# Weights of a two-layer decoder trunk laid out in HBM as the program loads them: one contiguous block a load

## What was changed

The host lays all weights out before the launch, in the order in which the program loads them. `parts_of_layer_a` cuts a_w_in and a_w_out into stacks of units, `parts_of_layer_b` cuts b_w_in, w_kv and b_w_out into one stack of 44. In each unit the bytes of a partition lie together (16 KB in the second layer, 8 KB for the units of 1 MB and 4 KB for those of 0.5 MB in the first), and the partitions follow one another. The loads then name a unit by its number. Same bytes go to the same places in the same order; the waits are the same. `raw_lr` becomes 128 pieces of 512 B.

```diff
+def rows_first(w):
+    k, c = w.shape[0] // P, w.shape[1]
+    return w.reshape(k, P, c).transpose(1, 0, 2)
...
+def parts_of_layer_b(w_in, w_kv, w_out):
+    import numpy as np
+    b, s, o, e = (rows_first(w) for w in (w_in, w_kv, w_out, np.ascontiguousarray(w_kv[:, 0:DI].T)))
+    parts = []
+    for u in range(UNITS):
...
+        parts.append(t.reshape(P, 2 * UE))
+    return np.stack(parts)
...
-        def half_unit(col, u):
-            return (w_a[:, KHALF * u:KHALF * (u + 1), col:col + DV], KHALF, DV, G_A + KHALF * u)
+        def half_unit(i, u):
+            return (a_vz[2 * i + u], KHALF, DV, G_A + KHALF * u)
 
         def qk_a(h, i):
-            return (w_a[:, :, h * P + i * GH * P:h * P + i * GH * P + P], KC, P, G_A)
+            return (a_qk[h + GH * i], KC, P, G_A)
 
         def out_unit(h, u):
-            return (o_a[:, 4 * h + 2 * u:4 * h + 2 * u + 2, :], 2, DM, G_OUT + 2 * u)
+            return (a_out[2 * h + u], 2, DM, G_OUT + 2 * u)
...
-                sp.dma_start(unit_view(raw[slot], unit), unit[0]).then_inc(raw_full[slot], 16)
+                sp.dma_start(raw[slot][:, 0:unit[1] * unit[2]], unit[0]).then_inc(raw_full[slot], 16)
...
-                    sp.dma_start(raw_lr[:, :, :], w_a[:, :, LRCOL:LRCOL + RANK]).then_inc(lr_in, 16)
+                    sp.dma_start(arena[:, 9536:9664], a_lr).then_inc(lr_in, 16)
...
-                sp.dma_start(slot_view(u), big_unit(u)).then_inc(w_in[PLACE[u]], 16)
+                sp.dma_start(ring[PLACE[u]], b_parts[u]).then_inc(w_in[PLACE[u]], 16)
```

More of the change, by code:

```diff
@@ L232, in staged, with parts_of_layer_a, trunk @@
     return n % 2, STAGED[n - 2][1:] if n >= 2 else None
-def trunk(nc, x, a_w_in, w_gate_up, a_w_out, wk0, w_kv, b_w_in, b_w_out, gains, final_norm, consts, core_consts, out):
+def rows_first(w):
+    k, c = w.shape[0] // P, w.shape[1]
+    return w.reshape(k, P, c).transpose(1, 0, 2)
+def parts_of_layer_a(w_in, w_out):
+    import numpy as np
+    w, o = rows_first(w_in), rows_first(w_out)
+    qk = np.stack([w[:, :, c:c + P] for c in range(0, DM, P)]).reshape(2 * GH, P, KC * P)
+    vz = np.stack([w[:, KHALF * u:KHALF * (u + 1), c:c + DV] for c in range(DM, LRCOL, DV) for u in range(2)])
+    lr = w[:, :, LRCOL:LRCOL + RANK].reshape(P, KC * RANK)
+    return qk, vz.reshape(4 * GH, P, UE), lr, np.stack([o[:, 2 * i:2 * i + 2, :] for i in range(2 * GH)]).reshape(2 * GH, P, UE)
+def parts_of_layer_b(w_in, w_kv, w_out):
+    import numpy as np
+    b, s, o, e = (rows_first(w) for w in (w_in, w_kv, w_out, np.ascontiguousarray(w_kv[:, 0:DI].T)))
+    parts = []
+    for u in range(UNITS):
+        n, i = u - u % 4, u % 4
+        pair_col = 512 * (i // 2) + (DI // 2) * (i % 2)
+        if n in (U_Q0, U_Q1, U_Q2, U_Z):
+            col = DI * {U_Q0: 0, U_Q1: 1, U_Q2: 2, U_Z: GROUPS}[n] + pair_col
+            t = b[:, :, col:col + 512]
+        elif n == U_WK:
+            t = e[:, :, 256 * i:256 * (i + 1)]
+        elif n == U_OUT:
+            h = (0, HH, 4, HH + 4)[i]
+            t = o[:, h:h + 4, :]
+        else:
+            col = DI * {U_K1: 1, U_K2: 2, U_V0: GROUPS, U_V1: GROUPS + 1, U_V2: GROUPS + 2}[n]
+            col += 512 * i if n in (U_K1, U_V1) else pair_col
+            t = s[:, :, col:col + 512]
+        parts.append(t.reshape(P, 2 * UE))
+    return np.stack(parts)
+def trunk(nc, x, a_qk, a_vz, a_lr, w_gate_up, a_out, b_parts, gains, final_norm, consts, core_consts, out):
     ctx = ExitStack()
@@ L392, in trunk @@
             sem(n) for n in ("x2_done", "ss_done", "root", "xf_done", "y_done", "out_done"))
[L394 to L398, removed]
-        def half_unit(col, u):
-            return (w_a[:, KHALF * u:KHALF * (u + 1), col:col + DV], KHALF, DV, G_A + KHALF * u)
+        def half_unit(i, u):
+            return (a_vz[2 * i + u], KHALF, DV, G_A + KHALF * u)
         def qk_a(h, i):
-            return (w_a[:, :, h * P + i * GH * P:h * P + i * GH * P + P], KC, P, G_A)
+            return (a_qk[h + GH * i], KC, P, G_A)
         def out_unit(h, u):
-            return (o_a[:, 4 * h + 2 * u:4 * h + 2 * u + 2, :], 2, DM, G_OUT + 2 * u)
+            return (a_out[2 * h + u], 2, DM, G_OUT + 2 * u)
         def v_a(h, u):
-            return half_unit(VCOL + h * DV, u)
+            return half_unit(h, u)
         def head_units(h, last):
-            units = [v_a(h, 0), v_a(h, 1), half_unit(ZCOL + h * DV, 0), half_unit(ZCOL + h * DV, 1)]
+            units = [v_a(h, 0), v_a(h, 1), half_unit(GH + h, 0), half_unit(GH + h, 1)]
             units += [out_unit(h - 1, 1)] if last else [qk_a(h + 1, 0), qk_a(h + 1, 1)]
@@ L427, in turns @@
                 body(h, Span(after(B_HEAD, HEAD, h), SHORT if h == GH - 2 else HEAD))
[L430 to L443, removed]
         def low_view(u):
@@ L1877 @@
     from concourse.bass_utils import run_bass_kernel_spmd
+    a_qk, a_vz, a_lr, a_out = parts_of_layer_a(np.asarray(a_w_in[0]), np.asarray(a_w_out[0]))
     shared = {n: np.ascontiguousarray(v) for n, v in dict(
-        x=x[0], a_w_in=a_w_in[0], w_gate_up=np.concatenate([a_w_gate_up[0], a_b_gate[0:1]], 0), a_w_out=a_w_out[0],
-        wk0=np.asarray(w_kv)[:, 0:DI].T, w_kv=w_kv, b_w_in=b_w_in[0], b_w_out=b_w_out[0],
+        x=x[0], a_qk=a_qk, a_vz=a_vz, a_lr=a_lr, w_gate_up=np.concatenate([a_w_gate_up[0], a_b_gate[0:1]], 0), a_out=a_out,
+        b_parts=parts_of_layer_b(np.asarray(b_w_in[0]), np.asarray(w_kv), np.asarray(b_w_out[0])),
         gains=np.concatenate([np.asarray(g).reshape(-1, P).T for g in (a_norm[0], kv_norm, b_norm[0], a_g_out[0])], 1),
```

## What the kernel has to compute

```python
def reference(x, a_norm, a_w_in, ..., w_kv, b_norm, b_w_in, b_w_out, final_norm):
    for i in range(DEPTH):                      # DEPTH = 2
        if i < N_A_LAYERS:
            h = rmsnorm(x, a_norm[i])
            x = x + gla_mixer(h, a_w_in[i], a_w_gate_up[i], a_b_gate[i], a_g_out[i], a_w_out[i])
            if i == N_A_LAYERS - 1:
                kv = (rmsnorm(x, kv_norm) @ w_kv).reshape(B, S, 2, N_GROUPS, DIL_HEADS, DIL_HEAD_DIM)
                k_shared, v_shared = kv[:, :, 0], kv[:, :, 1]
        else:
            j = i - N_A_LAYERS
            h = rmsnorm(x, b_norm[j])
            x = x + dilated_mixer(h, b_w_in[j], k_shared, v_shared, b_w_out[j])
    return rmsnorm(x, final_norm)
```

## The kernel as it stood

| | us |
|---|---|
| median of 3 timed runs (lowest to highest) | 742.64 (738.01 to 794.96) |
| profiled execution: span of its slowest core, core 0 | 746.6 |
| the other seven cores' spans in it | 720.7 to 736.9 |
| TensorE busy on core 0 | 688.1 |
| VectorE, ScalarE, GpSimd busy | 357.5, 261.3, 45.9 |
| moved by the DMA engines | 126.54 MB |

### One profiled run, no edit

How to read it: one execution, slowest core, us unless ns; L and a number is a source line. 1 busy time by engine, 2 the same in 40 slices (tenths; PEclk the granted TensorE clock), 3 DMA queues, 4 the chain that set the end, 5 groups by cost and what they waited for, 6 DMA issues and landing times.

```text
span 746.6 us, 9021 instructions; the slowest of 8 cores (720.7 to 746.6 us)
## 1 busy us (share of the span) xinstructions
PE 688.1 (92%) x3586; PEld 499.6 (67%) x3586; DVE 357.5 (48%) x817; ACT 261.3 (35%) x486; POOL 45.9 (6%) x62
## 2 busy tenths in 40 slices
PE   4899999999999999999999489995959999999785
PEld 3688888888888888888886245552417736569561
DVE  3777277672776737855685221221125348522001
ACT  5555353253532535442424223332134424322000
POOL 0041001310013100320000000000000000000000
PEclk9999999999999999999999889998858878888989
DMA  7331143311333113331399989999998999855592
GB/s 212 114 111 31 28 145 130 112 29 30 119 107 113 30 28 119 108 113 57 79 215 250 273 242 279 232 272 275 277 314 235 283 283 309 288 161 183 153 341 98
DMA packets 69372, 126.54 MB, mean 170 GB/s; under 512 B 2609, under 2 KB 19121, under 8 KB 69330
## 3 DMA queue, kind: packets, MB, share of 16 engines
q1 hardware_dynamic: 69330, 125.97, 56.3%
HBM read 125.70 MB, written 0.26 MB: 169 GB/s over the span
## 4 chain that ended last, share of the span: by engine, by line
PE 77%; DMA 19%; ACT 1%; DVE 1%; issue 1%; SPq 0%; ACTq 0%; DVEq 0%
PE PJ L1359 44%; PE PJ L1588 9%; PE AT L1359 8%; DMA arena<-in_b_w_in 8%; DMA wstore<-in_w_kv 5%; DMA arena_f<-in_b_w_in 4%; PE AT L1472 3%; PE PJ L1596 2%; DMA arena<-in_b_w_out 2%; PE PJ L1649 2%; PE PJ L1807 1%; PE AT L1495 1%; DMA x<-in_x 1%; PE AT L1416 1%; PE PJ L1657 1%
## 5 line engine op out<-in xcount | busy, mean ns | idle before, releaser
L1359 PE MATMUL PJ<-wstore_r,hT_hi 128*128 128x512 f32 x512 | 159.9, 393 | 0.0
L1359 PEld LDWEIGHTS PJ<-wstore_r,hT_hi 128*128 128x128 f32 x512 | 94.6, 188 | 19.0
L567 ACT ACTIVATE wstore_r<-wstore,gain 128x128 fp32r<-128x128 f32 (+2 forms) x144 | 78.0, 618 | 68.6 <-PE PJ L1359 68.6
L1359 PE MATMUL PJ<-wstore_r,hT_lo 128*128 128x512 f32 x256 | 99.9, 390 | 0.0
L1359 PE MATMUL PJ<-wstore_r,arena_r 128*128 128x512 f32 x400 | 97.2, 397 | 0.0
L878 DVE SCALAR_TENSOR_TENSOR wstore_r<-wstore,gain,wstore_r 128x128 fp32r<-128x128 f32 (+2 forms) x144 | 87.8, 669 | 16.4 <-ACT wstore_r L567 16.3
L1588 PE MATMUL PJ<-arena,arena_f 128*64 128x512 f32 x208 | 87.0, 678 | 4.4 <-DMA wstore<-in_w_kv 4.4
L1588 PE MATMUL PJ<-wstore,arena_f 128*64 128x512 f32 x144 | 79.2, 705 | 10.1 <-DMA arena<-in_b_w_in 10.1
L1359 PEld LDWEIGHTS PJ<-wstore_r,arena_r 128*128 128x128 f32 x400 | 75.7, 190 | 17.6 <-DVE x L967 0.2
L1359 PEld LDWEIGHTS PJ<-wstore_r,hT_lo 128*128 128x128 f32 x256 | 48.0, 188 | 10.3
L967 DVE TENSOR_TENSOR x<-PJ,x 128x512 f32<-128x512 f32 x64 | 42.8, 687 | 23.6 <-PE PJ L1359 23.3
(11 more groups left out here) (232 smaller groups left out, 996.3 us busy)
## 6 DMA issues: line engine op xcount, KB each, us to landing
arena<-in_w_kv SPq DMA_DIRECT2D x11, 2048.0 KB, 22.4
wstore<-in_w_kv SPq DMA_DIRECT2D x9, 2048.0 KB, 25.3
wstore<-in_a_w_in SPq DMA_DIRECT2D x16, 1024.0 KB, 6.4
arena<-in_b_w_in SPq DMA_DIRECT2D x8, 2048.0 KB, 28.6
wstore<-in_b_w_in SPq DMA_DIRECT2D x6, 2048.0 KB, 25.2
wstore<-in_a_w_out SPq DMA_DIRECT2D x8, 1024.0 KB, 6.0
arena<-in_b_w_out SPq DMA_DIRECT2D x3, 2048.0 KB, 21.7
wstore<-in_a_w_in SPq DMA_DIRECT2D x8, 512.0 KB, 4.6
```

The lines of the kernel that those rows point to most:

```text
L567: ins = nc.scalar.activation(dst[:, j, :], src[:, j, :], ACT.Copy, scale=gain[:, unit[3] + j:unit[3] + j + 1])
L1359: ins = nc.tensor.matmul(out_ap, stat_[a], mov[b], start=start and i == 0, stop=stop and i == 2)
```

## On the chip

New time over old: 0.933, so faster.

The changed kernel takes 689.34 us, median of 4 runs (686.97 to 691.71; the kernel before took 738.01 to 794.96 in four runs beside them). Its ratio to the kernel before, on the same chip, is 0.933 [0.926, 0.940]: faster. Forecast were 695 us and 678 to 722. The profiled execution took 691.71 us, its slowest core (4) spans 689.9, the others 679.4 to 687.8. Lines stand 17 lower than before: the products of the own tokens are L1605 (were L1588), the transposes L1623 (L1606), the value products L1817 and L1824 (L1800, L1807), the output projection L1838 (L1821), SP's loads L542 (L525), ScalarE's staging copy L727 (L710).

A forecast was written before the change was run, and what follows sets the result against it. The second layer was taken to wait for its weights: 746.6 - 33.3 - 5.9 - 8.4 - 1.0 + 6.5 = 704.5 us, less 4.0 is 700.5; 680.5 without the lowered clock. Taken: 695 us, range 678 to 722.

The forecast's parts named there:

- Step 1: Second layer's 44 loads: 6.1 us each against 7.5 us of TensorE work, removing waits of 26.3 + 5.9 us.
- Step 2: TensorE's slow clock after each long wait for weights goes with the waits: -8.4 us.
- The lowered clock from 521 us: Core 0's mean clock of 0.78 from 521 to 684 us: without it, 24 us less, 680.5 us.
- step 4: First layer's start: low-rank weights as 128 pieces of 512 B instead of 1,024 of 64 B, -1 us.
- The bridge of -4.0 us: Median of the runs shown, 742.6 us, lies 4.0 below the profiled 746.6, which makes 704.5 into 700.5.
- Step 3: Last five loads, from 696.71 us: 4 to 5 us of waiting remain and some 2 of slow clock, +6.5 us.
- Step 5: SP's issue of loads: long issues where the queue is full, two taking 17.97 us, should vanish; priced at nothing.
- Supply still binds: Rival, second layer: shared memory gives only 295 GB/s, 7.1 us a load; 715 us, chance 0.20.
- Only the packet's fixed part goes: Rival, second layer's loads: contention stays, only packet overhead shrinks; about 730 or 729 us, chance 0.05.
- The clock takes it back: Rival, second layer: TensorE without breaks is granted only 0.80 of its clock; 743 us, chance 0.05.
- Rows alias: Rival, all loads: the new power-of-two pitch of 16 KB slows them to 247 GB/s; 776 us, chance 0.05.

The follow-up runs named there:

- half_loads: The changed kernel with 21 of the 44 second-layer units fetching only the first 8 KB a partition: 685.52 us, ratio 0.928 to the kernel before.
- pitch_704k: The changed kernel with units side by side, so a partition's 16 KB pieces lie 704 KB apart: median 719.67 us, ratio 0.929 to the kernel before.
- a_only: The kernel before with only the first layer's weights laid out anew: 756.15 us, ratio 1.003 to the kernel before.
- p2k_contig: The changed kernel with contiguous units, each partition's 16 KB cut into 8 pieces of 2 KB: 721.67 us, ratio 0.955 to the kernel before.
- b_win_36k: The kernel before with only the rows of b_w_in padded from 32 to 36 KB: 710.03 us, ratio 0.963.

## Looking back

### Why the prediction was right, and where it was off

**Step 1, the second layer's loads: right, with too wide a margin.** Taken were 6.1 us a load and 344 GB/s; from 450 to 600 us it is 334 GB/s, 6.3 us. The 7.5 us of TensorE's work a load were too many: between 404.5 and 638.6 us, with 34 loads issued as forecast, it is 6.9, near the 6.8 that the prediction gave in brackets for a core at full clock. So the margin is 0.6 us a load and not 1.4. The supply is ahead all the same, the waits before L1605 are gone, and half_loads shows that TensorE is the bound. The lower bound of 5.4 us a load was never near: it took the price of a KB from a lone load (41 ns), and with queued loads on all cores it is 48. Of b_w_out the prediction named both differences, the longer rows and the contiguous unit, and could not say how much each is worth. The experiments do: 3.8% for the pitch of b_w_in, about 3% for length.

**Step 2, slow clock behind waits: right in kind.** From 404 to 640 us the mean clock is 0.99. The stretches of the earlier trace rows are gone except at the end.

**The lowered clock from 521 us: the step that was mis-sized.** The prediction took 695 us, three quarters of the way to a sum in which core 0's lowered clock (0.78 of the earlier trace rows) stays and costs 24 us. It did not stay: in all four runs all eight cores have mean clocks of 0.988 to 0.998. Nor was it peculiar to the profiled execution: in 22 of the 31 timed runs of the kernel before made beside the experiments some core's mean clock is below 0.95, in the ten of the kernel after none is below 0.986. The sum without it is 704.5 - 24 = 680.5 us of span, where core 4 has 689.9. Of these 9.4 us (two different cores, so the parts are rough) 5.0 are idle time (12.1 were left over by the sum, 46.8 - 39.2 + 4.5, and 17.1 measured: 3.0 at the end, 1.0 before L1623, 1.0 in small pieces), 3.4 are busy time (265.4 and 268.8) and 1.0 is step 4. So the weight on the lowered clock, +14.5 us, covered that the other terms together took too much away. What brings such a stretch wasn't settled, and it is not tied to waiting for weights alone: in the profiled run of pitch_704k core 7 had 0.95 in the window below, and a span of 695.5 us:

```profile
404.00:640.00 236.00, 234.12 (x1263) 139.97 (x1263) 96.96 (x191) 90.42 (x160) 0.00 (x0) 0.95 0.94 310
```

**The bridge of -4.0 us from the profiled execution to the median: wrong in sign.** It set one execution's span against the median of others. A run's time is some 1.8 us above the span of its slowest core (691.71 and 689.9), so the sum for the kind that was measured is 682.3 us, 7.0 below the median of 689.3. That 695 came out 5.7 us above it, and not further off, is in part luck: two errors of opposite sign stood against each other.

**Step 3, the end: right in kind, too small on the slowest core.** Forecast were 4 to 5 us of waits; core 4 has 7.5, the other cores 4.2 to 7.4. The chain that ended last (start, length):

```profile
638.59 9.81 DMA wstore<-in_b_parts
658.28 17.37 DMA arena<-in_b_parts
675.69 6.37 PE PJ L1838 x16
```

The five loads take from 638.59 to 675.65 us, 37.1 where 3 + 5 x 6.1 = 33.5 was taken: the first lands after 9.8 us, the other four follow every 6.8, with 320 GB/s from 645 to 674 us. The last block takes 6.4 us where 3.7 and some 2 of slow clock were taken; it runs at the lower clock behind the last wait (0.62 from 674 us on).

**Step 4, the start: missed.** -1 us was taken; a_only has 1.003 [0.996, 1.009], and TensorE's wait for x at the start, before and after, is no shorter:

```profile
PE AT L1416 <- DMA x<-in_x: 8.3, 1, 8.3
...
PE AT L1433 <- DMA x<-in_x: 9.1, 1, 9.1
```

Over the eight cores it is 7.4 to 8.8 us before and 8.0 to 9.1 after. The 1,024 small pieces were not on the path.

**Step 5, issue: right in the price, with a row misread.** The issues take 0.33 us at the median now; no run shows what that is worth by itself. But the two issues of 17.97 us were not long ones: the row runs from the start of the first to the end of the second, and SP's wait for a free buffer lies between. Each took at most 1.23 us:

```profile
L525 SPq DMA_DIRECT2D arena<-in_b_w_out x3: 368/582/1233, 697.1 to 723.5; - x3
```

Long issues there were, up to 10.5 us for w_kv.

**The rivals.** Supply still binds: no, 334 GB/s where it has 295. It describes p2k_contig, though: 301 GB/s are 7.0 us a load, just above TensorE's 6.9, and 712.6 and 717.9 us are the 715 of this rival. Contiguous units with pieces of 2 KB would have given it. Only the packet's fixed part goes: no; the pitch was a cost of its own and went. The 4.5% of the Trainium skill (DMA: Bandwidth & Descriptors, Why small descriptors are slow) gave an estimate of some 730 us; b_win_36k alone has 710. The clock takes it back: no, TensorE was busy 99% of the 236 us at clock 0.99. Rows alias: not in the contiguous block, whose pitch is 16 KB, a power of two (why it is spared no run shows); at 1 MB it gave 797 us and 246 GB/s, where the rival had 776 us by 247.

### What to carry over

When DMA engines are busy and the rate is low, work out the time per packet by stage and compare arrays: a different time for packets of one size can be a sign of the pitch, and padding a row by 4 KB is a test of one line that here gave more than half of the gain. Then lengthen the pieces, 2 KB to 4 KB first, which gave some 20 us where 4 KB to 16 KB gave 6. When the supply is no longer the bound, ask what comes back as clock (a quarter of the gain on six cores here, half on the slowest), and size a disturbed stretch of one profiled core by several runs before letting it into a forecast.

### What the hardware showed unexpectedly

Queued reads of HBM lose a quarter of their rate at a pitch of exactly 1 MB (246 against 336 GB/s), even in pieces of 16 KB, and lose nothing at 704 KB or 1 MB + 4 KB; pieces of 2 KB lose a fifth at 32 KB against 36 KB (262 against 328 GB/s in the mean of the eight cores, 129 against 102 ns a piece on the slowest core of each run). The fp32 products of L1605 take 596 ns whether the DMA engines write SBUF at 225 or at 309 GB/s.
